# Rotary scores of cached sequences in a decoder step: the query held in TensorE in four column groups, and the result turned

**Trace summary.** The page is one execution under the profiler, slowest core; times in us unless marked ns, Lnnn a source line. Parts: engine busy times, 40 slices in busy tenths (PEclk is TensorE's granted clock), DMA queues, the critical chain, the costliest instruction groups (busy, mean ns, idle before and its releaser), DMA issues.

```text
span 1257.2 us, 23960 instructions
## 1 busy us (share of the span) xinstructions
PE 1208.9 (96%) x9212; PEld 1086.8 (86%) x9212; DVE 800.7 (64%) x1347; ACT 511.8 (41%) x925; POOL 198.2 (16%) x342
## 2 busy tenths in 40 slices
PE   6999999979999899999999999999899999999998
PEld 6987867769997799999999777777699969999998
DVE  6677675765774776654556857756667567766442
ACT  5232433253352455643432324233444334665331
POOL 2252422410000000000012723334000000000000
PEclk9999999989999999999999999999899999999999
DMA  9635764743579545554574556558346793545552
GB/s 369 223 84 159 232 185 146 233 170 134 180 295 371 204 179 180 173 196 169 191 257 180 158 166 196 164 167 285 114 160 235 302 393 113 199 169 190 178 181 89
DMA packets 76913, 250.40 MB, mean 199 GB/s; under 512 B 11473, under 2 KB 46625, under 8 KB 56449
## 3 DMA queue, kind: packets, MB, share of 16 engines
q1 hardware_dynamic: 61408, 197.22, 44.4%
q0 software_dynamic: 13424, 45.47, 11.1%
q10 hardware_dynamic: 1968, 6.18, 1.2%
HBM read 241.60 MB, written 7.46 MB: 198 GB/s over the span
## 4 chain that ended last, share of the span: by engine, by line
PE 79%; DVE 7%; DMA 5%; issue 4%; ACT 3%; PEld 1%; POOL 0%; POOLq 0%; SPq 0%; DVEq 0%; ACTq 0%; PEldq 0%
PE ps L1491 50%; PE ps L1500 19%; DMA ring<-in_units 3%; DMA big<-in_pages 2%; PE ps L1771 2%; DVE ring_r L786 1%; PE ps L1934 1%; PEld ps L1491 1%; DVE ssn L1128 1%; PE ps L1730 1%; PE ps L1731 1%; ACT big_r L466 1%; DVE rB L809 1%; DVE xg_r L802 1%; ACT qkA L466 1%
## 5 line engine op out<-in xcount | busy, mean ns | idle before, releaser
L1491 PE MATMUL ps<-qkA_r,ring_r 128*128 128x264 f32 x880 | 251.2, 285 | 0.0
L1500 PE MATMUL ps<-wuq_b,latT 128*128 128x260 f32 x1024 | 249.3, 394 | 1.1 <-ACT sc L466 0.9
L1500 PEld LDWEIGHTS ps<-wuq_b,latT 128*128 128x128 f32 x1024 | 192.7, 194 | 46.6 <-issue 14.6
L387 POOL DMA_DIRECT2D big<-in_pages x256 | 138.4, 541 | 213.2 <-DVEq L750 182.7
L1491 PEld LDWEIGHTS ps<-qkA_r,ring_r 128*128 128x128 f32 x880 | 167.2, 190 | 0.0
L1491 PE MATMUL ps<-big_r,ring_r 128*128 128x264 f32 x512 | 145.5, 284 | 0.0
L786 DVE TENSOR_TENSOR ring_r<-ring,latT_r 128x2048 fp32r<-128x2048 f32 x41 | 94.0, 2292 | 55.0 <-ACT latT_r L466 54.2
L466 ACT ACTIVATE latT_r<-ring 128x2048 fp32r<-128x2048 f32 (+1 forms) x43 | 80.7, 1876 | 105.0 <-DMA ring<-in_units 105.0
L466 ACT ACTIVATE qkA<-ps 128x512 f32<-128x512 f32 x86 | 51.0, 593 | 150.6 <-PE ps L1500 139.9
L1491 PE MATMUL ps<-xg_r,latT_r 128*128 128x264 f32 (+1 forms) x384 | 109.8, 286 | 0.0
L1128 DVE TENSOR_REDUCE ssn<-qkA 128x8 f32<-128x512 f32 x86 | 59.0, 686 | 70.2 <-ACT qkA L466 65.6
(11 more groups left out here) (378 smaller groups left out, 2881.7 us busy)
## 6 DMA issues: line engine op xcount, KB each, us to landing
ring<-in_units SPq DMA_DIRECT2D x135, 1024.0 KB, 4.9
big<-in_pages POOLq DMA_DIRECT2D x256, 144.0 KB, 3.4
latT<-in_pages SPq DMA_DIRECT2D x256, 128.0 KB, 2.7
big<-in_units SPq DMA_DIRECT2D x12, 1024.0 KB, 9.7
mat<-in_mats POOLq DMA_DIRECT2D x2, 2048.0 KB, 12.0
mat<-in_units SPq DMA_DIRECT2D x4, 1024.0 KB, 8.7
xg<-in_memt SPq DMA_DIRECT2D x2, 1024.0 KB, 5.6
out_mk<-latT ACTq DMA_DIRECT2D x2, 1024.0 KB, 3.9
```

The lines of the kernel that those rows point to most:

```text
L387: pool.dma_start(lat[:, s, pg, :], pages[bass.ds(at_page[pg] * DEPTH + l, 1), :, 256:544] .rearrange("a p n -> p (a n)")).then_inc(lat_in[ ...
L1491: ins = mm(out, a(i, k), b(j, k), start=first and k + n == 0, stop=last and k == KD - 1 and n == 2)
L1500: ins = mm(out, a, b, start=i == 0, stop=i == len(pairs) - 1)
```

**Starting point.**

| what | before |
|---|---|
| median of 3 runs | 1260.04 us (1254.64 to 1262.67) |
| span of the profiled execution | 1257.2 us |
| TensorE matmul busy (PE) | 1208.9 us, 96% |
| TensorE weight load busy (PEld) | 1086.8 us, 86% |
| VectorE busy (DVE) | 800.7 us, 64% |
| ScalarE busy (ACT) | 511.8 us, 41% |
| GpSimd busy (POOL) | 198.2 us, 16% |
| chain that ended last, by engine | PE 79%, DVE 7%, DMA 5%, issue 4%, ACT 3% |

**Task.**

```python
latent = jnp.concatenate([past_latent, latent_new], axis=1)
krope = jnp.concatenate([past_krope, k_rope_raw], axis=1)
k_nope = jnp.einsum('bsc,chd->bshd', latent, w_uk)
k = jnp.concatenate([k_nope, broadcast(krope, (B, S, MLA_HEADS, QK_ROPE))], axis=-1)
k = _rmsnorm(k, g_qk_k)                      # over the 96 columns of a head
k = jnp.concatenate([k[..., :QK_NOPE], _rope(k[..., QK_NOPE:], pos_k)], axis=-1)
s = jnp.einsum('bqhd,bkhd->bhqk', q, k) * QK_HEAD ** -0.5
o = jnp.einsum('bhqk,bkhd->bqhd', softmax(s), v)
```

**Change tried.** Before, each block of four pages' rotated keys was the stationary operand and 16 query columns moved; the scores came out with the positions on the partitions. Now the query, padded with zeros to 32 columns, is stationary in one of four 32-column groups and the keys of four pages move, 128 columns at a time. The four groups' results fill 128 partitions of one PSUM tile. VectorE copies that tile to SBUF (`rots`), and one TensorE transpose turns it. `rotary(b)` moves from after pair 0 of the next sequence to after pair 6 of its own; the transpose takes the place where it was. VectorE takes the copy after the reduction `ssr` of pair 6.

```diff
--- before.py
+++ after.py
@@ -93,7 +93,7 @@
     s_lat=0, s_raw=0, s_norm=0, s_ready=0, seq_in=0, rot_in=0,
     lat_ready=0, qk_raw=0, head_root=0, qk_norm=0, qk_ready=0, vp_ready=0, soft_in=0, soft_p=0, soft_t=0, mix_heads=0,
     gate_in=0, gate_la=0, gate_dec=0, qbd_ready=0, att_ready=0, gvs_ready=0, gst_ready=0, gla_state=0, gla_raw=0, mix_side=0,
-    kr_rot=0, dec_max=0, dec_in=0, dec_sum=0, olat_ready=0, km_raw=0, km_stat=0, km_ready=0,
+    kr_rot=0, rot_out=0, dec_max=0, dec_in=0, dec_sum=0, olat_ready=0, km_raw=0, km_stat=0, km_ready=0,
     xq_raw=0, xq_stat=0, xk_ready=0, xv_sum=0, head_out=0, x_in=0, x_p=0, x_t=0, hot_q=0, xs_in=0, hot_p=0, xs_out=0, xo_ready=0,
     ff_in=0, ff_done=0,
 
@@ -170,7 +170,7 @@
         sel = sb("sel", [P, B * H])
         olat = sb("olat", [P, 2, B, H])
         qg = sb("qg", [NOPE, H, B])
-        qbs = sb("qbs", [P, 2, 32])
+        qbs = sb("qbs", [P, 2, 2, 32])
         sprod = sb("sprod", [QK, H, B])
         gqk = sb("gqk", [P, 4])
         ptab = sb("ptab", [1, B * PAGES], mybir.dt.int32)
@@ -211,6 +211,7 @@
         vp = within(m, 0, 2, 512)
 
         o4 = within(qkB_f, 1024, 256)
+        rots = within(qkB_f, 1280, P)
         krQ = within(qkA_f, 1216, PAGES, ROPE)
         ssm = tmp[:, 512:512 + NM]
         sS, squares = within(xg_f, 0, 4, 384), within(xg_f, 0, 6, TP)
@@ -852,6 +853,7 @@
             dve.wait_ge(pool_step, 1)
             dve.wait_ge(once_in, 16)
             v.memset(snew[:, :, :], NEG)
+            v.memset(qbs[:, :, :, :], 0.0)
             dve.sem_inc(sems["tile_free"], 4)
             dve.sem_inc(sems["pair_sc"], 2)
             dve.sem_inc(sems["pair_sum"], 3)
@@ -885,7 +887,7 @@
 
                 def rotary_queries(b):
 
-                    step(v.tensor_copy(qbs[:, b % 2, :], qblk[:, b, :, :, :].rearrange("p s j h -> p (s j h)")))
+                    step(v.tensor_copy(qbs[:, b % 2, :, 0:16], qblk[:, b, :, :, :].rearrange("p s j h -> p s (j h)")))
                     tell("rot_in")
 
                 for i in range(NZ):
@@ -1140,7 +1142,9 @@
                     step(v.tensor_scalar(mean, mean, 1 / QK, EPS, ALU.mult, ALU.add))
                     tell("d_moment")
                     dve.wait_ge(sems["pair_sc"], at["pair_sc"].next(PAGES // 2))
-                    freed(v.tensor_tensor(scw[:, 0:PAGES, :], sc[:, b % 2, :, :], t[:, 0:64].rearrange("p (g h) -> p g h", h=H), ALU.add))
+                    turned = t[:, 0:P].rearrange("p (g r) -> p g r", g=4)[:, :, 0:16]
+                    freed(v.tensor_tensor(scw[:, 0:PAGES, :].rearrange("p (g j) h -> p g (j h)", g=4),
+                                          sc[:, b % 2, :, :].rearrange("p (g j) h -> p g (j h)", g=4), turned, ALU.add))
 
                 def maxima(b):
 
@@ -1223,6 +1227,8 @@
                                 split_unit(hi_mk)
                             wait("kr_sq")
                             step(v.tensor_reduce(ssr[:, :], krQ[:, :, :], AXX, ALU.add))
+                            freed(v.tensor_copy(rots[:, :], tile()[:, 0:P]))
+                            tell("rot_out")
                         elif n == 7 and mem and l == 0:
                             newton(P, NM + 2, rBm[:, :])
 
@@ -1784,9 +1790,17 @@
                     wait("rot_in")
                     wait("kr_rot")
                     t = bank()
-                    for g in range(4):
-                        ins = product(t[:, 16 * g:16 * g + 16], [(krC[:, g, :], qbs[:, b % 2, 0:16]), (krS[:, g, :], qbs[:, b % 2, 16:32])])
+                    for j, keys_of in enumerate((krC, krS)):
+                        for g in range(4):
+                            ins = mm(t[32 * g:32 * g + 32, 0:P], qbs[:, b % 2, j, :], keys_of[:, g, :], start=j == 0, stop=j == 1)
                     ready(ins)
+
+                def turned_scores():
+
+                    wait("rot_out")
+                    t = bank()
+                    pe.sem_inc(passed["pe"], 1)
+                    ready(nc.tensor.transpose(t[:, 0:P], rots[:, :], ident))
 
                 def latents(t):
 
@@ -1801,7 +1815,7 @@
                     for n in range(PAGES // 2):
                         pair(b, n)
                         if n == 0 and b:
-                            rotary(b - 1)
+                            turned_scores()
                         if n == 5:
                             wait("kr_sq")
                             t = bank()
@@ -1819,6 +1833,8 @@
                                 for a in range(2):
                                     ins = mm(t[:, NM + a:NM + a + 1], ssm[:, P * a:P * a + P], ones[:, 0:1], start=True, stop=True)
                                 ready(ins)
+                        elif n == 6:
+                            rotary(b)
                         fill(b, n)
 
                 for b in range(B):
@@ -1833,7 +1849,7 @@
                         ready(tiles_of(u, tokens, a, NM, i + a == 0), a == 1)
 
 
-                rotary(last)
+                turned_scores()
                 mem_keys(0)
                 mem_keys(1)
                 values(last)
```

**Forecast.** The prediction took TensorE, nearly always busy and in order, to bound the two cached-sequence stages. 4.5 - 1.4 - 1.2 = 1.9 us a stage, 3.8 in two, gave 1256 us, range 1249 to 1263.

**After the run.** Run time went up by 1.5%.

The changed kernel took 1276.38 us (median, 1276.24 to 1281.22) against 1257.75 us for the kernel before in the same comparison. The ratio is 1.0151, with a 95% interval of 1.0125 to 1.0177: slower by 1.5%, about 19 us.

What follows compares the result with a forecast made beforehand.

Steps and rivals of the forecast that it cites:

- What the form saves: Cached-sequence stages: cheaper products save about 0.9 us of TensorE a sequence, counted in five of eight, 4.5 us a stage.
- The cost at the end of the stage: Before the memory keys, the turned scores need VectorE's reduction and copy after its split: about 1.2 us a stage.
- The stall: Fifth sequence: scores right after the seventh pair need rotated keys that VectorE finishes later; TensorE stalls 1.4 us.
- The way to slower: VectorE delivers rotated keys late in most sequences; TensorE stalls further 0.8 us in each of 16: about 1269, chance 0.06.

Runs made afterwards that it cites:

- the last sequence as before: The changed kernel with the last sequence of each layer computed in the old form and at the old place: 1269.85 us, ratio 1.0081.
- VectorE's backlog made smaller: The changed kernel with four VectorE operations moved from before the first sequence's rotated keys to the second sequence: 1264.42 us, ratio 1.0049.

**Why the prediction was wrong.**

The main cause of the 19 us: the change made TensorE wait for VectorE at a place where VectorE lies behind with other work. TensorE idled 22.2 us ahead of the new rotary products, in 11 waits of up to 4.7 us. When the products read a constant table of the same size, so that there was nothing to wait for, the same kernel took 1252.13 us instead of 1276.38.

- **What the form saves: right in size, in part by luck.** I had put the saving that counts at 4.5 us a layer and 1.2 us of new cost at the end, so 6.6 us for both layers without a stall. The kernel whose products read the constant table was faster than the kernel before by a ratio of 0.9958, 5 us. I had it evenly in five of eight sequences, though, and it came otherwise. An interval here is the stretch from one sequence's rotary-key transposes to those of the next. In the first layer the second and the fourth interval gained 1.1 us each, the first nothing, the fifth 2.6 (28.96 to 26.32), where the granted clock was 1.00 instead of 0.94, and the seventh 1.7, where I had expected none. That the sum fits is in part luck. The products fell from 14.8 us to 6.0 in a stage, 0.75 us a sequence, inside the 0.55 to 1.1 that I gave. The Trainium skill, "TensorEngine Tiling (Array Packing)", Theoretical Speedup, allows up to four times for a dimension of at most 32. From 14.8 to 6.0 is a factor of 2.5 between two different forms; on products of one kind the trace agrees: eight full-width matmul instructions of 260 columns take 1.92 us, 0.24 each, and those in 32-column groups with 256 columns 0.068 each, a factor of 3.5.
- **The cost at the end of the stage: right.** I had expected 1.2 us, since the turned scores come before the memory keys. It was 1.4 in both layers (in the first, memory keys at 288.34, split done at 286.91).
- **The stall: the step that failed.** I counted one stall of 1.4 us a layer, from the fifth sequence, whose keys came at 192.1 when TensorE would have gone on at 190.7. That reading was fair (the wait there was 1.07 us), but I took the sequence I had looked at for the only one. In the first sequence VectorE still has prompt work to do: the wait was 4.69 us, in the fourth 2.74, in the sixth 2.23. The sum was 11.6 us in the first layer and 10.6 in the second, against my 1.4 each. With the first sequence of each layer alone put back to the old form and place the kernel took 1266.95 us. With four VectorE operations moved out of that sequence, 3 us of work, the wait there fell from 4.69 to 3.25 us and the kernel took 1264.42; the same move in the kernel before made no difference (1259.74). That shows VectorE's backlog as what was waited for.
- **The lower clock: not in the sum at all.** After the 4.7 us of idle time TensorE ran at a granted clock of 0.58 for 5 us, and the pair after it took 2.58 us instead of 1.95. With useless products in the waits of the first and fourth sequences the clock stayed at 1.00 and the kernel took 1269.97 us, 6.4 less. By that run about a third of the loss came from there. The share is not exact, since the clock also varies where nothing of the change acts: with the first sequence put back, the fifth interval took 33.82 us at a clock of 0.80 in one layer and 27.45 at 1.00 in the other, with the same work and the same idle time.
- **The way to slower.** I had named late keys as the strongest way, with 0.8 us more in each of 16 sequences and 1269 us, and gave slower 6%. The mechanism was the true one. But it isn't spread evenly: a few sequences carry it, and the clock adds to it.
- **What I did not see: the second hand-over.** The new form passes through VectorE twice, for the rotated keys and for the copy that is transposed. With the products one pair later (1264.18 us) the wait for the keys fell to 3.4 us and the wait for the copy rose from 5.1 to 23.6. With the products at their old place (1264.89 us) the copy was waited for, 12.9 us. So the old place would not have saved the change.

Moving the one wait into the kernel before, without any other change, cost more than the whole change (1290.81 us). There the same matmuls took 13.5 us longer in all and 15.0 us of idle time were added. The changed kernel had cheaper products to set against its waits, and its fifth intervals ran at the full clock (27.45 us), where that kernel took 31.60 and 34.83 us.

Open: what sets the lower clock in stretches where TensorE is hardly idle. And two runs (the last sequence as before, VectorE's backlog made smaller) gave back more than the intervals they touch account for.

**What to carry to other kernels.**

When a product is moved forward, compare, in every iteration, when its input is ready with when the consumer now reaches it; here slack of 1.2 us hid a VectorE that was 4.7 us behind the new place, in two iterations of sixteen above all. A form that saves one engine time but adds a round trip through another pays only where that other engine is abreast: with the new form left out of the three sequences of each layer chosen from those intervals, and the products after pair 7 in the other five, the kernel took 1251.43 us, faster than both. After a wait of several us, count the slower clock that follows as well.

**What the runs showed of the hardware that was not expected.**

Filling a wait with useless matmuls made the kernel faster: 1276.38 to 1269.97 us, with the granted clock of the first interval at 1.00 instead of 0.90.

The clock was low also where TensorE had not idled: in the kernel before the fifth interval (from the rotary-key transposes of the fifth sequence to those of the sixth), 28.96 us, was busy throughout at a granted clock of 0.94; the changed kernel, with 1.07 us of idle time in it, had 1.00 there.

In the first sequence two of four very small VectorE operations took long. All eight `TENSOR_SCALAR` of 128x8 elements in the trace of the kernel after (duration min, median, max in ns):

```profile
L1021 DVE TENSOR_SCALAR qsb<-area,con x8: 235/246/1253, 88.6 to 718.1; 128x8 f32<-128x8 f32 x8
```

And one that took long, beside what GpSimd did then:

```profile
90.26 1.31 POOL L432 TENSOR_TENSOR y<-y,area 128x528 f32<-128x528 f32 x1 [0.18 <-POOL y L431]
90.42 1.18 DVE L1021 TENSOR_SCALAR qsb<-area,con 128x8 f32<-128x8 f32 x1
```

It took 1.18 us instead of 0.25 and ended at 91.60, when GpSimd's operation ended (91.57). The traces bear out that the two are linked. In the kernel before, too, each operation that took long (1.18 to 1.34 us) ended 0.03 us after such a GpSimd operation. In the two kernels in which these operations were moved to the second sequence, no arithmetic of GpSimd ran beside them, and all sixteen took 0.23 to 0.24 us. What the two engines share is not shown.
